# Score products with q's remainder on half of TensorE's rows, the two maps' next to each other

**Trace summary.** The page is one execution under the profiler, slowest core; times in us unless marked ns, Lnnn a source line. Parts: engine busy times, 40 slices in busy tenths (PEclk is TensorE's granted clock), DMA queues, the critical chain, the costliest instruction groups (busy, mean ns, idle before and its releaser), DMA issues.

```text
span 1816.0 us, 30873 instructions
## 1 busy us (share of the span) xinstructions
PE 1716.9 (95%) x10662; PEld 1570.6 (86%) x10662; DVE 1188.6 (65%) x2313; ACT 1031.5 (57%) x2031; POOL 409.1 (23%) x563
## 2 busy tenths in 40 slices
PE   6999999899999989997599999999999999999994
PEld 6789798689999978886499999999999999999993
DVE  4442433277777864327778777787777877778776
ACT  4433333278888982111367666676666666666665
POOL 1222302244445542221101111001110011100113
PEclk9999999899999999998699999999999999999997
DMA  7455636554444744333767777777777787776784
GB/s 231 122 170 181 185 111 154 150 156 144 148 142 132 204 112 143 111 108 123 266 224 254 260 249 261 245 257 260 243 248 249 248 266 254 231 263 243 258 291 189
DMA packets 203609, 367.08 MB, mean 202 GB/s; under 512 B 39183, under 2 KB 64783, under 8 KB 202959
## 3 DMA queue, kind: packets, MB, share of 16 engines
q1 hardware_dynamic: 190268, 320.92, 52.5%
q0 software_dynamic: 13248, 44.96, 9.5%
HBM read 321.67 MB, written 50.45 MB: 205 GB/s over the span
## 4 chain that ended last, share of the span: by engine, by line
PE 47%; DVE 3%; ACT 1%; POOL 1%; issue 0%; DMA 0%; DVEq 0%; ACTq 0%; POOLq 0%
PE psum L1969 21%; PE psum L1971 10%; PE psum L1988 3%; PE psum L1990 3%; PE psum L1992 3%; PE psum L1989 3%; PE psum L1991 3%; DVE weight_parts L1652 1%; PE psum L1955 1%; DVE raw_weights L1714 1%; PE psum L1952 1%; ACT weight_parts L1838 0%; DVE top_at L1308 0%; DVE affT L1310 0%; ACT xT_e L1870 0%
## 5 line engine op out<-in xcount | busy, mean ns | idle before, releaser
L1969 PE MATMUL psum<-x_parts,weight_parts 128*128 128x384 f32 x2048 | 586.0, 360 | 2.0 <-DVE x_parts L1701 2.0
L1971 PE MATMUL psum<-x_parts,weight_parts 128*128 128x192 f32 x2048 | 513.8, 251 | 0.0
L1652 DVE TENSOR_TENSOR weight_parts<-raw_weights,weight_parts 128x1024 fp32r<-128x1024 f32 x384 | 451.5, 1221 | 69.5 <-ACT weight_parts L1838 69.5
L1838 ACT ACTIVATE weight_parts<-raw_weights 128x1024 fp32r<-128x1024 f32 x384 | 382.3, 1055 | 27.9 <-PE psum L1992 16.3
L1971 PEld LDWEIGHTS psum<-x_parts,weight_parts 128*128 128x128 f32 x2048 | 392.5, 192 | 0.6
L1969 PEld LDWEIGHTS psum<-x_parts,weight_parts 128*128 128x128 f32 x2048 | 385.8, 188 | 2.8 <-DVE x_parts L1701 2.2
L552 PE MATMUL psum<-x_hi,w_parts 128*128 128x512 f32 x624 | 193.9, 390 | 1.6 <-DVE kS L419 1.6
L1589 POOL DMA_INDIRECT x<-y_p,index x15 | 24.1, 1608 | 637.4 <-DVE y_s L1709 637.4
L1865 ACT ACTIVATE h_parts<-up_sum 128x192 fp32r<-128x192 f32 x128 | 46.7, 365 | 173.7 <-DVE up_sum L1667 173.7
L1143 PE MATMUL psum<-w_o_parts,mixed_parts 128*128 128x512 f32 x576 | 139.7, 399 | 4.3 <-DVE w_o_parts L1234 4.3
L779 POOL TENSOR_TENSOR logits_da<-logits_da 128x512 f32<-128x512 f32 (+1 forms) x96 | 103.8, 1103 | 171.7 <-DVE logits_da L863 171.7
(11 more groups left out here) (207 smaller groups left out, 3103.5 us busy)
## 6 DMA issues: line engine op xcount, KB each, us to landing
raw_weights<-in_w_gate SPq DMA_DIRECT2D x32, 2048.0 KB, 7.8
raw_weights<-in_w_up SPq DMA_DIRECT2D x32, 2048.0 KB
raw_weights<-in_w_down SPq DMA_DIRECT2D x32, 2048.0 KB, 7.8
mixed<-in_w_in SPq DMA_DIRECT2D x96, 256.0 KB, 4.2
q_parts<-q SPq DMA_DIRECT2D x192, 128.0 KB, 3.0
bias_da<-da_rows SPq DMA_DIRECT2D x32, 512.0 KB, 4.2
q<-mixed POOLq DMA_DIRECT2D x96, 128.0 KB, 3.0
mixed<-in_x SPq DMA_DIRECT2D x12, 512.0 KB, 5.8
```

The source lines that it names most:

```text
L1652: dve.tensor_tensor(part_half(u, 1, half), src, part_half(u, 0, half).bitcast(F32), ALU.subtract).then_inc(split, 1)
L1838: act.activation(part_half(u, 0, half), src, ACT.Copy).then_inc(rounded, 1)
L1969: pe.matmul(out.rearrange("p (h n) -> p h n", h=2), w[:, 0, k, cols], x_parts[:, k, :, :], start=(k == 0), stop=False)
L1971: mm = pe.matmul(out[:, 0:SLOTS], w[:, 1, k, cols], x_parts[:, k, 0, :], start=False, stop=(k == KT - 1))
```

**Old kernel.**

| what | value |
|---|---|
| time, median of 3 | 1816.84 us (1816.41 to 1817.06) |
| profiled execution, its time / its span | 1817.82 us / 1816.0 us |
| TensorE busy, share of the span | 95% |
| VectorE busy | 65% |
| ScalarE busy | 57% |
| GpSimd busy | 23% |
| first and last score product of attention | 350.2 us to 664.5 us |

**Reference program.**

```python
logits = jnp.einsum('bqhmd,bkhmd->bhmqk', qblk, k).astype(jnp.float32) * scale   # head dim 64
logits = logits + bias[None, :, None]
p = jax.nn.softmax(logits, axis=-1)
attn = p[:, :, 0] - lam * p[:, :, 1]                                              # the two maps, m = 0, 1
return jnp.einsum('bhqk,bkhe->bqhe', attn.astype(v.dtype), v)
```

**Change tried.** For a differential item the products are put in another order, and those with q's remainder take 64 rows. First both maps' products of q's rounded part run, over 128 rows. Then, for each 512 keys, come the two maps' products of q's remainder, map 0's with rows 0 to 63 and map 1's with rows 64 to 127; each takes only the half in which `kS` has k's rounded part, so that the product of the two remainders is no longer in the sum. Each map's `scores_ready` comes with its last product. Windowed items stay as they were.

```diff
+                def differential_scores(it, slot, k0, width):
+
+                    for m in range(2):
+                        ge(pe, logits_ready, 2 * it.n - 1 + m)
+                        for c in range(0, width, 512):
+                            pe.matmul(bank(p, 2 * m + c // 512), q_parts[:, slot, m, 0, :],
+                                      p.kS[:, 2 * it.row + m, k0 + c:k0 + c + 512], start=True, stop=False)
+
+                    for c in range(0, width, 512):
+                        for m in range(2):
+                            own = slice(HD * m, HD * (m + 1))
+                            mm = pe.matmul(bank(p, 2 * m + c // 512), q_parts[own, slot, m, 1, :],
+                                           p.kS[own, 2 * it.row + m, k0 + c:k0 + c + 512], start=False, stop=True,
+                                           tile_position=(HD * m, 0))
+                            if c == width - 512:
+                                mm.then_inc(scores_ready, 1)
+
                 def scores(it):
...
+                    if it.differential:
+                        differential_scores(it, slot, k0, width)
+                        return
                     for m in range(2):
                         ge(pe, logits_ready, 2 * it.n - 1 + m)
                         for c in range(0, width, 512):
                             w = min(512, width - c)
                             for part in range(2):
-                                k_src = p.kS[:, 2 * it.row + m, k0 + c:k0 + c + w] if it.differential \
-                                    else p.wkS[:, m, bass.ds(k0, w)]
-                                mm = pe.matmul(bank(p, 2 * m + c // 512, w), q_parts[:, slot, m, part, :], k_src,
-                                               start=(part == 0), stop=(part == 1))
+                                mm = pe.matmul(bank(p, 2 * m + c // 512, w), q_parts[:, slot, m, part, :],
+                                               p.wkS[:, m, bass.ds(k0, w)], start=(part == 0), stop=(part == 1))
                         mm.then_inc(scores_ready, 1)
```

**Estimate beforehand.** TensorE was taken to bound attention. Overlap would save at most 19.3 us, little of the sample items' 3.9 counted; full drains cost 16 us (about 1814 us), a partial drain was expected: gain about 10 us, 1807 us, range 1798 to 1819.

**Outcome.** Change in run time: +0.67%.

The changed kernel takes 1829.71 us (1828.31 to 1830.5, 6 runs) against 1816.95 us for the kernel before on the same chip: a ratio of 1.0067, interval 1.0057 to 1.0078. It is slower by about 12.8 us.

A forecast was written before the change was run, and what follows sets the result against it.

The forecast's parts named there:

- TensorE sets the pace: In attention, TensorE bounds the kernel: busy for 79.85 of 80 us in the prompt stage.
- VectorE's own round: In a prompt pair, VectorE's eviction to its last operation's end takes 6.65 us; a round of 6.93 us still holds it, barely.
- The first map's delay: In the differential scores, the first map ends behind the second's first products, so VectorE starts an estimated 0.4 us later.
- The two halves stream at once: In the differential scores, half-row products overlap: four slots become two, saving 0.48 us a prompt item, one slot a sample item.
- A partial drain at the switch: Between full and half rows, a full drain loses 0.17 us, twice an item, 16 us over 48 items; less was expected.
- The prediction's own sum: Over attention, overlap saves 15.4 us in 32 prompt items and 3.9 us in 16 sample items, 19.3 us at most.
- The way to slower that was named: In the differential scores, halves run one after the other and both switches drain: adds 16 us, 1833 us; slower had 0.15.

**Why the prediction was wrong.**

**The outcome and its cause.** A gain of about 10 us was forecast (1807 us); the kernel became 12.8 us slower (1829.71). The main cause is the new order of the score products, not the half rows. With both maps' products of q's rounded part first, VectorE gets the first map 2.04 us after the scores begin, not 1.37. That delay runs through VectorE's evictions (its reading of the scores out of the banks), ScalarE's exponentials and ScalarE's copies out of banks 1 and 3 (outputs of earlier items, which TensorE has transposed into them), for which the next differential scores wait. This round sets the period in place of TensorE's own work, and a pair of items, one differential and one windowed, went from 7.41 us to about 7.6 to 7.7. Shown from both sides: the order alone, over full rows, took 1830.03 us; the changed kernel with only that wait put behind the two products that don't write those banks took 1819.53 us, against 1817.55 for the kernel before.

**Two steps failed.** The delay of the first map was checked against the wrong round of waits, and that made the loss. The switch between full and half rows was taken to cost only a part of 0.17 us, and that took the gain away: even with the wait moved, where the round no longer sets the period, the half rows were not faster than the kernel before.

**TensorE sets the pace: right of the kernel before, but the slack beside it was checked on the wrong round.** The prediction held VectorE's own round, 6.65 us from one eviction to the end of its work for the pair, against the 6.93 us that would remain of a pair, and found that it fits. It did: VectorE waits over 1.1 us for the scores in the changed kernel. The round that didn't fit goes through three engines and comes back to TensorE by a wait that had hardly shown before: the copies ended 0.47 us ahead of the scores. The waits list of the kernel before gave TensorE and its weight loads about 2 us on those copies in all of attention, and that sum did not tell how near the wait was; the distance from the end of the copy to the start of the scores did.

**The first map's delay: mis-sized.** It was taken as 0.4 us and measured 0.67. At 0.4 us the longer round would by the same sum have come to about 7.3 us, what TensorE itself needs in the changed kernel (7.59 less a wait of 0.26); no run shows this. The loss would have been spared, but the gain would hardly have come: with that wait moved the half rows took 1819.53 us, against 1817.55 before.

**The two halves stream at once: right.** The half-row products of the two maps start together, and the four of a prompt item take 0.66 us in the changed kernel, where four full ones took 0.96. With the price of the switch behind them taken out, they cost two slots. The Trainium skill, TensorEngine Tiling (Array Packing), Tiling Modes, says that different tiles can execute in parallel; the trace agrees.

**A partial drain at the switch: wrong, the price is full.** It was estimated at up to 0.17 us, with less expected. With half-row and full products taking turns the kernel took 1876.3 us and each switch cost 0.19 us. Two switches, 0.38 us, eat most of the 0.48 us that a prompt item saves, and more than the 0.24 us of a sample item: TensorE's part of a pair falls by 0.09 us in the prompt part and rises by 0.12 to 0.13 us in the sample part. Over 32 and 16 items that is 2.9 us won and about 2 us lost. The prediction's own sum says the same: 19.3 us at most, less 48 times 0.38 us, leaves 1 us. The same section of the Trainium skill says that a change of the tiling mode drains TensorE; the trace agrees that a change costs time, and doesn't tell a drain from a weight load that is no longer hidden.

A price could have been read beforehand. The prediction said that no row of the kernel before shows a switch, but its experts' part has some: eight transposes on 64 rows stand between products on 128 rows (start, us, line, operation, count).

```profile
1322.02 0.84 PE L1955 MATMUL psum<-ident_r,rows_s 64*128 64x64 f32 x8
1322.79 0.50 PE L1988 MATMUL psum<-weight_parts,h_parts 128*128 128x512 f32 x1
1323.12 0.39 PE L1989 MATMUL psum<-weight_parts,h_parts 128*128 128x512 f32 x1
1323.35 0.40 PE L1990 MATMUL psum<-weight_parts,h_parts 128*128 128x512 f32 x1
```

These transposes follow each other in 0.085 us (the seventh starts at 1322.53), so that eight should take 0.68 us; the first full product starts after 0.77, and the second 0.33 us behind the first, where the next comes after 0.23. That is 0.09 and 0.10 us more, 0.19 us for the switch back to full rows. The switch into the half rows took 0.10 us there: the last transpose on 128 rows starts at 1321.84, 0.18 us ahead, where those too are 0.085 us apart. At these 0.29 us a pair of switches, 48 of them would have taken 14 of the 19.3 us.

**The way to slower that was named: near in time, wrong in kind.** It had the halves run one after the other and both switches drain, 1833 us. The measured time is near it by luck: the halves overlap, and the loss of the prompt part comes from the order. The sample part grew by 3.1 us in the changed kernel and by 1.1 us with the order alone (one execution of each), so there the half rows with their switches are about two thirds of it.

**What is left.** With the wait moved, the new order took 1819.53 us with half rows and 1819.88 us with full ones, about 2 us above the kernel before at 1817.55. What these 2 us are was not taken apart; by the starts, they lie at the beginning of the prompt part and in the sample part.

**What to carry to other kernels.**

Before an operation is reordered on the engine that sets the pace, follow its earliest consumer through all engines back to that engine, and compare the delay with the time between the end of each releaser on the way and the start of its waiter; a wait that hardly shows in the list may be 0.47 us from being the bound, and less when the handover from releaser to waiter counts (0.14 us here). Before products are put on half of the rows, look in the whole trace for a place where the kernel already switches, and read a price there. Products that overlap in two row halves must stand in runs long enough to pay for the two switches around them: here one run of two pairs saves 0.48 us and pays 0.38, one of a single pair loses. Where a buffer is shared, put the wait just ahead of the first write that needs it: that alone brought 10 us back here.

**What the runs showed of the hardware.**

- A half-row product of 512 columns behind a full one, or a full one behind a half-row one, starts 0.42 to 0.43 us after it when they take turns (521.81, 522.23, 522.65, 523.08), where full products follow each other in 0.24 us, at a granted clock of 1.00.
- TensorE's busy time doesn't show that price: with half-row and full products taking turns, eight switches an item, it counts as busy for 80 of 80 us. The starts show it, and the idle time of the weight loads shows where it arises. The changed kernel's waits of weight loads (engine and tile, releaser, us in all, times, longest), in the prompt part from 420 to 580 us:

```profile
PEld psum L958 <- issue: 7.7, 21, 0.4
PEld psum L944 <- ACT logits_wa L905: 6.2, 17, 0.4
```

Both are the switches, 0.37 us of idle loading each, where full products have hardly any: the load ahead of the first half-row product, and the load ahead of the transposes behind the last. The second is put down to ScalarE, whose exponentials of that item were long done. The idle time is a sign of a switch and not its price: it was 0.24 us where the products take turns, and the price 0.19 us in both kernels.
